# Two-layer hybrid decoder on one core: norm, transposes and router of each tile placed between the halves of the next tile's out-projection, logits token by token

## What was changed

In both mixers VectorE now scales and evicts a tile in turn (before, the scaling of the next tile came ahead of the eviction), and TensorE's in-projection of the first tile begins as soon as the first half of its features is evicted, with later tiles' transposes between its parts. Ahead of the router TensorE runs the first half of the next tile's out-projection after the second half of this one, then this tile's transposes, then the routing of the tile before. The routing matmul has the tokens as its stationary side and writes logits token by token into bank 5, so that the copy of the transposed logits and their transposes are gone. GpSimd issues the first two gathers of each pass straight from `fetch`, without a copy to `fetch_now`, and the counts of `fetch_copied` are two less a pass. The diff, without the hunks that only drop names, adapt counts or give `project_out` the half as an argument:

```diff
...
@@ -546,7 +545,9 @@
                     pool.wait_ge(s.fetch_done, 4 * b + 2)
                     pool.sem_inc(s.pool_turn, 1)
                     for u in range(2):
-                        gather(b, 0, u)
+                        pool.indirect_dma_start(out=xg[u], out_offset=None, in_=xn_dram.rearrange("t (h d) -> (t h) d", h=2),
+                                                in_offset=bass.IndirectOffsetOnAxis(ap=fetch[:, u:u + 1], axis=0),
+                                                bounds_check=2 * TOKENS - 1, oob_is_err=False).then_inc(s.xg_in[u], 16)
                     with pool.Fori(0, N_EXPERTS // 2 - 1) as i:
                         for u in range(2):
 
...
@@ -756,23 +755,23 @@
             dve.wait_ge(gain_ps, 1)
             link(V.tensor_copy(gain[:, :, :], ps[:, 5, 0:4 * CHUNKS].rearrange("p (z c) -> p z c", z=4)))
 
-            def norm(z, before=lambda t: None):
-
-                tok = token_major[z % 2][:, :].rearrange("p (t d) -> p t d", t=TILES)
+            def normed_x(z, t):
+
+                dve.wait_ge(N[z].rstd_done, N[z].base["rstd_done"] + t + 1)
+                V.tensor_scalar(token_major[z % 2][:, D_MODEL * t:D_MODEL * (t + 1)], x_res[:, t, :], sumsq[:, t:t + 1], None, ALU.mult).then_inc(N[z].xn_done, 1)
+
+            def xT_out(z, t):
+
                 tr = feature_major[z % 2][:, :].rearrange("p (c n) -> p c n", c=CHUNKS)
-                for step in range(TILES + 2):
-                    if step < TILES:
-                        before(step)
-                    t = step - 1
-                    if 0 <= t < TILES:
-                        dve.wait_ge(N[z].rstd_done, N[z].base["rstd_done"] + t + 1)
-                        V.tensor_scalar(tok[:, t, :], x_res[:, t, :], sumsq[:, t:t + 1], None, ALU.mult).then_inc(N[z].xn_done, 1)
-                    t = step - 2
-                    if 0 <= t < TILES:
-                        for g in range(2):
-                            dve.wait_ge(N[z].xT_ps, N[z].base["xT_ps"] + 2 * t + g + 1)
-                            V.tensor_tensor(tr[:, 4 * g:4 * g + 4, PARTS * t:PARTS * t + PARTS], ps[:, 6 + g, :].rearrange("p (c n) -> p c n", c=4),
-                                            gain[:, z, 4 * g:4 * g + 4].unsqueeze(2).broadcast_to([PARTS, 4, PARTS]), ALU.mult).then_inc(N[z].xT_done, 1)
+                for g in range(2):
+                    dve.wait_ge(N[z].xT_ps, N[z].base["xT_ps"] + 2 * t + g + 1)
+                    V.tensor_tensor(tr[:, 4 * g:4 * g + 4, PARTS * t:PARTS * t + PARTS], ps[:, 6 + g, :].rearrange("p (c n) -> p c n", c=4),
+                                    gain[:, z, 4 * g:4 * g + 4].unsqueeze(2).broadcast_to([PARTS, 4, PARTS]), ALU.mult).then_inc(N[z].xT_done, 1)
+
+            def norm(z):
+                for t in range(TILES):
+                    normed_x(z, t)
+                    xT_out(z, t)
 
             def heads_of(v):
                 return v.rearrange("p (h d) -> p h d", d=HEAD)
...
@@ -908,10 +907,17 @@
 
             def moe(l):
                 s = L[l]
-                norm(2 * l + 1, lambda t: project_out(l, t))
+                z = 2 * l + 1
+                project_out(l, 0, 0)
+                for t in range(TILES):
+                    project_out(l, t, 1)
+                    normed_x(z, t)
+                    if t < TILES - 1:
+                        project_out(l, t + 1, 0)
+                    xT_out(z, t)
                 dve.wait_ge(s.router_in, 128)
 
-                dve.wait_ge(s.logits_done, 1)
+                dve.wait_ge(s.logits_done, TILES)
                 link(V.tensor_tensor(logit[:, :, :], ps[:, 5, 0:TILES * N_ROUTER].rearrange("p (t n) -> p t n", t=TILES),
                                      b_router[:, :].unsqueeze(1).broadcast_to([PARTS, TILES, N_ROUTER]), ALU.add))
                 lg, le = logit[:, :, 0:N_GROUPS], logit[:, :, N_GROUPS:]
...
@@ -1108,13 +1114,13 @@
                         last = T.transpose(ps[:, 6 + g, PARTS * j:PARTS * j + PARTS], tok[:, t, at:at + PARTS], ident)
                     last.then_inc(N[z].xT_ps, 1)
 
-            def x_by_features(z, t):
-
-                pe.wait_ge(N[z].xT_done, N[z].base["xT_done"] + 2 * t + 2)
-
-            def project(out, src, cols, w, lo, hi):
-
-                for c in range(CHUNKS):
+            def x_by_features(z, t, g=1):
+
+                pe.wait_ge(N[z].xT_done, N[z].base["xT_done"] + 2 * t + g + 1)
+
+            def project(out, src, cols, w, lo, hi, chunks=range(CHUNKS)):
+
+                for c in chunks:
                     last = T.matmul(out, src[:, c, cols], w[:, c, lo:hi], start=c == 0, stop=c == CHUNKS - 1)
                 return last
 
...
@@ -1197,14 +1203,18 @@
                     last.then_inc(m.conv_ps, 1)
                 transpose_x(0, 0)
                 for t in range(TILES):
-                    if t < TILES - 1:
-                        transpose_x(0, t + 1)
-                    x_by_features(0, t)
                     if t == 0:
                         pe.wait_ge(m.w_in_a, 16)
                     if t >= 2:
                         pe.wait_ge(m.idx_raw_done, t - 1)
-                    project(ps[:, t % 2, 0:N_IDX0], hT0, slice(PARTS * t, PARTS * t + PARTS), w_idx, 0, N_IDX0).then_inc(m.idx_ps, 1)
+                    for g in range(2):
+                        x_by_features(0, t, g)
+                        last = project(ps[:, t % 2, 0:N_IDX0], hT0, slice(PARTS * t, PARTS * t + PARTS), w_idx, 0, N_IDX0, range(4 * g, 4 * g + 4))
+                        if t == 0 and g == 0:
+                            transpose_x(0, 1)
+                    last.then_inc(m.idx_ps, 1)
+                    if t + 2 < TILES:
+                        transpose_x(0, t + 2)
                 pe.wait_ge(m.w_in_b, m.base["w_in_b"] + 16)
                 for t in range(TILES):
                     if t >= 2:
@@ -1271,16 +1281,18 @@
                             last = T.transpose(ps[:, 6 + (3 * t + g) % 2, PARTS * j:PARTS * j + PARTS], qk_rot1[:, t % 2, at:at + PARTS], ident)
                         last.then_inc(m.qkT_ps, 1)
                 for t in range(TILES):
-                    if t < TILES - 1:
-                        transpose_x(2, t + 1)
-                    x_by_features(2, t)
                     if t >= 2:
                         pe.wait_ge(m.raw_done, m.base["raw_done"] + t - 1)
                     for g, arrived in enumerate(("w_in_a", "w_in_b", "w_in_c")):
                         if t == 0:
                             pe.wait_ge((m.w_in_a, m.w_in_b, m.w_in_c)[g], m.base[arrived] + 16)
                         hi = min(512 * g + 512, N_QK1)
-                        last = project(ps[:, 3 * (t % 2) + g, 0:hi - 512 * g], hT1, slice(PARTS * t, PARTS * t + PARTS), w_in1, 512 * g, hi)
+                        for half in range(2):
+                            x_by_features(2, t, half)
+                            last = project(ps[:, 3 * (t % 2) + g, 0:hi - 512 * g], hT1, slice(PARTS * t, PARTS * t + PARTS), w_in1, 512 * g, hi,
+                                           range(4 * half, 4 * half + 4))
+                        if t == 0:
+                            transpose_x(2, g + 1)
                     last.then_inc(m.in_ps, 1)
                     if t >= 2:
                         if t == 2:
@@ -1310,25 +1322,21 @@
                         pe.wait_ge(s.router_in, 128)
                     x_by_features(z, t)
                     for c in range(CHUNKS):
-                        last = T.matmul(ps[0:N_ROUTER, 4, PARTS * t:PARTS * t + PARTS], w_router[:, c, :], xnT[:, c, PARTS * t:PARTS * t + PARTS],
+                        last = T.matmul(ps[:, 5, N_ROUTER * t:N_ROUTER * (t + 1)], xnT[:, c, PARTS * t:PARTS * t + PARTS], w_router[:, c, :],
                                         start=c == 0, stop=c == CHUNKS - 1)
-                    last.then_inc(s.logitT_ps, 1)
-
+                    last.then_inc(s.logits_done, 1)
+
+                project_out(l, 0, 0)
                 for t in range(TILES - 1):
-                    project_out(l, t)
-                transpose_x(z, 0)
-                project_out(l, TILES - 1)
-                route(0)
-                transpose_x(z, 1)
-                transpose_x(z, 2)
-                route(1)
-                transpose_x(z, 3)
-                route(2)
-                route(3)
-                pe.wait_ge(s.logitT_done, 1)
-                for t in range(TILES):
-                    last = T.transpose(ps[:, 5, N_ROUTER * t:N_ROUTER * (t + 1)], logitT[:, PARTS * t:PARTS * t + PARTS], ident[0:N_ROUTER, 0:N_ROUTER])
-                last.then_inc(s.logits_done, 1)
+                    project_out(l, t, 1)
+                    project_out(l, t + 1, 0)
+                    transpose_x(z, t)
+                    if t:
+                        route(t - 1)
+                project_out(l, TILES - 1, 1)
+                route(TILES - 2)
+                transpose_x(z, TILES - 1)
+                route(TILES - 1)
```

(31 more changed lines are left out.)

## The computation

```python
x = x + mixer(rms_norm(x)) @ w_out            # layer 0: gated conv and sparse attention; layer 1: dilated attention
xt = rms_norm(x, ffn_norm)
p_group = softmax(xt @ w_rg + b_rg)           # 4 groups, the best one is taken
le = einsum('nd,gde->nge', xt, w_re) + b_re   # 8 experts in each group, the best two of the chosen group
pe_top, e_sel = top_k(softmax(le_sel), 2)
gates = pg_top * pe_top / sum(pe_top)
h = silu(xb @ w_gate[e]) * (xb @ w_up[e])     # D_EXPERT = 512, 32 experts a layer
y[token] += gate * (h @ w_down[e])
x = x + y
```

## The kernel as it stood

| | before |
|---|---|
| median of 3 runs | 1529.31 us (1528.75 to 1532.29) |
| the profiled execution: its time | 1529.59 us |
| its span in the trace | 1527.8 us |
| TensorE busy | 1428.8 us, 94% |
| VectorE busy | 617.9 us, 40% |
| ScalarE / GpSimd busy | 318.3 us, 21% / 192.0 us, 13% |
| DMA queue of the weights, share of 16 engines | 70.1% |
| mean granted TensorE clock | 0.977 |

### Its profile

One profiled execution on the slowest core, in us unless ns is written; L12 is line 12 of the kernel. 1 busy time (PEld: TensorE's weight loads), 2 busy tenths in 40 slices (PEclk: granted clock), 3 DMA queues, 4 the chain that ended last, 5 costly groups with the idle time before them and its releaser, 6 DMA issues.

```text
span 1527.8 us, 22421 instructions
## 1 busy us (share of the span) xinstructions
PE 1428.8 (94%) x8621; PEld 782.1 (51%) x8683; DVE 617.9 (40%) x1251; ACT 318.3 (21%) x669; POOL 192.0 (13%) x257
## 2 busy tenths in 40 slices
PE   6999999599999999999989899996999999999996
PEld 4644554454554555555445666453555555455453
DVE  3389331524334334334333556124334333333333
ACT  2120430111211211211211266100211211211120
POOL 2435200101001001000013500001000000000100
PEclk9999999799999999999999989997999999999999
DMA  8120440599999999999910150426999999999994
GB/s 311 71 82 0 169 166 28 204 404 419 419 418 421 419 419 421 420 419 421 409 42 1 72 209 2 176 108 278 406 419 419 418 420 421 419 420 421 420 421 170
DMA packets 82160, 446.84 MB, mean 292 GB/s; under 512 B 20338, under 2 KB 21394, under 8 KB 32944
## 3 DMA queue, kind: packets, MB, share of 16 engines
q1 hardware_dynamic: 76976, 437.54, 70.1%
q0 software_dynamic: 5120, 8.41, 1.5%
HBM read 448.01 MB, written 6.29 MB: 297 GB/s over the span
## 4 chain that ended last, share of the span: by engine, by line
PE 88%; DVE 5%; POOL 2%; issue 2%; ACT 1%; DMA 1%; SPq 0%; DVEq 0%; POOLq 0%; ACTq 0%
PE ps L1363 30%; PE ps L1421 15%; PE ps L1118 13%; PE ps L1385 10%; PE ps L1196 5%; PE ps L1346 2%; PE ps L1142 2%; PE ps L1132 2%; PE ps L1155 2%; DVE x_res L1003 2%; PE ps L1373 1%; PE ps L1108 1%; PE ps L1313 1%; POOL head_ss L462 1%; PE ps L1166 1%
## 5 line engine op out<-in xcount | busy, mean ns | idle before, releaser
L1363 PE MATMUL ps<-ring,buf 128*64 128x256 f32 x2816 | 326.0, 384 | 1.8 <-DVE buf L977 1.8
L1363 PEld LDWEIGHTS ps<-ring,buf 128*64 128x64 f32 x2816 | 200.3, 138 | 116.3 <-issue 24.8
L1118 PE MATMUL ps<-w_mix,buf 128*128 128x512 f32 (+3 forms) x704 | 248.8, 514 | 0.0
L1385 PE MATMUL ps<-buf 128*128 128x512 bf16 x706 | 177.6, 386 | 19.7 <-issue 9.5
L1118 PEld LDWEIGHTS ps<-w_mix,buf 128*128 128x128 f32 x704 | 134.1, 192 | 109.1 <-issue 91.7
L1003 DVE TENSOR_TENSOR x_res<-x_res,ps 128x512 f32<-128x512 f32 x256 | 170.9, 687 | 41.1 <-PE ps L1385 40.1
L1421 PE MATMUL ps<-ring,buf 128*64 128x512 f32 x704 | 155.9, 595 | 3.9 <-issue 3.8
L987 DVE TENSOR_TENSOR buf<-buf,ps 128x256 f32<-128x256 f32 x64 | 27.0, 421 | 318.5 <-PE ps L1363 318.5
L1363 PE MATMUL ps<-w_mix,buf 128*64 128x256 f32 x1280 | 146.5, 381 | 0.0
L1385 PEld LDWEIGHTS ps<-buf 128*128 128x128 bf16 x768 | 61.1, 98 | 123.3 <-DVE x_res L1003 47.5
L1363 PEld LDWEIGHTS ps<-w_mix,buf 128*64 128x64 f32 x1280 | 90.2, 137 | 51.9 <-issue 9.8
(11 more groups left out here) (152 smaller groups left out, 1150.9 us busy)
## 6 DMA issues: line engine op xcount, KB each, us to landing
ring<-in_w_gate_dram SPq DMA_DIRECT2D x44, 2048.0 KB, 26.1
ring<-in_w_up_dram SPq DMA_DIRECT2D x44, 2048.0 KB, 23.6
ring<-in_w_down_dram SPq DMA_DIRECT2D x44, 2048.0 KB, 26.4
w_mix<-in_w_gate_dram SPq DMA_DIRECT2D x20, 2048.0 KB, 24.3
w_mix<-in_w_up_dram SPq DMA_DIRECT2D x20, 2048.0 KB, 23.3
w_mix<-in_w_down_dram SPq DMA_DIRECT2D x20, 2048.0 KB, 28.1
w_mix<-in_w_out_dram SPq DMA_DIRECT2D x2, 4096.0 KB, 13.0
ring<-in_w_in_dram SPq DMA_DIRECT2D x1, 6144.0 KB, 27.1
```

Source lines behind the costliest of these rows:

```text
L1118: last = T.matmul(out, src[:, c, cols], w[:, c, lo:hi], start=c == 0, stop=c == CHUNKS - 1)
L1363: last = T.matmul(ps[CAP * hf:CAP * hf + CAP, 1 + part, 0:256], x_c, w[:, c, 256 * hf:256 * hf + 256], start=c == 0, stop=c == CHUNKS - 1)
L1385: last = T.matmul(ps[:, 6 + n % 2, :], token_hot[:, t, :], y_part[:, j, 512 * hf:512 * hf + 512], start=j == 0, stop=j == 2)
```

## Timing with the edit

New time over old: 0.9959, so close to no change.

The kernel after takes 1524.08 us (median of 11 runs, 1521.7 to 1526.9) against 1530.02 us before (11 runs, 1527.1 to 1533.29): a ratio of 0.9959, with a 95% interval of 0.9948 to 0.9970. That is 5.9 us less.

The account below looks back on a forecast made before the run. In the expert stages TensorE is busy for 295 of 300 us and DMA carries 419 GB/s, so earlier shifts move the end equally. Sum: -4.5 - 5.5 + 3 = -7 us, 1522.3 us, range 1517.5 to 1526.5.

Parts of the forecast that it names:

- The router fronts: Ahead of the router, both layers: the new order looks worse, +1.5 us a layer, +3 us in both.
- what is won ahead of an expert stage is kept to the end: Expert stages: their stream starts once the first weight part is used up, so earlier shifts move the end by the same amount.
- The start of layer 0: Layer 0's first projection: with tile 0 evicted first and the projection in halves, it begins near 10.5, not 16.3: about -4.5 us.
- Layer 1: Start of layer 1: all transposes lie within tile 0's projection and TensorE alone binds: about -5.5 us.
- Routing a tile: Router front: one tile's routing costs 2.2 us against 1.91, in a condition given as +2 us a layer.
- The added waiting: Router front, around tile 3 after the last half of the out-projection: some 2.5 us more of bare waiting.
- the late slot loads could touch the first gather: Router front: later loads of three extra slots may touch the first gather; with logits at 3.5 us a tile, +6 a layer.

## Looking back

### Why the forecast was right, and where a term was off

The forecast was 1522.3 us, 7 us less than before, and 1524.08 us was measured, 5.9 us less. The main cause of the gain is what the change does in the two mixers, ahead of their attention: with only that put back the kernel took 1533.75 us, 9.7 us more than the kernel after. The router fronts, after which the change is named, lose time: with the mixers put back and the fronts changed, the kernel was 3.7 us slower than the kernel before (2.9 to 7.7 by the 95% interval).

- That what is won ahead of an expert stage is kept to the end was right from the end of the first weight part on. From there to the last down-projection all kernels took 449.6 to 453.1 us, whatever came ahead. The first part itself was left out of the sum: it took 5.0 to 6.6 us, as the granted clock came back to 2.4 GHz sooner or later in it, and can give back part of what was won.
- The start of layer 0 was said to gain 4.5 us, as VectorE evicts tile 0 before it scales tile 1 and TensorE begins the index projection at about 10.5 us. It began at 10.55 us instead of 16.30, 5.8 us earlier. The out-projection of that layer began 3.9 us earlier (209.2 against 213.1), and by the difference of two kernels (1533.75 us with both mixers put back, 1528.97 with layer 1's alone) the start is worth 4.8 us. So of the earlier start 1.9 us by the two traces, or 1.0 by the medians, are lost again within the mixer; the forecast had 1.3.
- Layer 1 was said to gain 5.5 us, as tile 3's transposes come while tile 0 is projected (its features reached VectorE at 798.61 us instead of 815.95) and the chain of norm and rotation no longer makes TensorE wait. The wait of 4.26 us fell to 0.30, and putting layer 1's mixer back cost 4.9 us and brought the wait back (4.27). With TensorE's order put back and VectorE's kept, the kernel took 9.0 us more than the kernel after: the new order of one engine alone is worse than the old pair.
- The router fronts were said to lose 3 us together; they lose 3.7. The sign and the size held, but the sizes inside it didn't. Routing a tile was put at 2.2 us with 128 columns to load and 36 to stream; at the full clock it took 1.87 to 1.95, about the 1.87 to 1.94 of before. The added waiting was put at 2.5 us a layer and came to 2.1 (1.62 and 0.94 us, against 0.44 before). What the forecast missed is the clock: it had counted TensorE's waits for tile 3 as bare waits, but the granted clock fell to 1.2 GHz behind them, and tile 3's routing took 3.63 us, 1.7 more than at the full clock. That these misses nearly cancelled is luck.
- That the 3.63 us are the clock is shown: with the two waits filled by matmuls that nobody reads, the clock stayed at 2.4 GHz and the same routing took 1.98 us, though that kernel as a whole took 1527.13 us, 3.0 more than the kernel after. That the waits are what brings the clock down isn't: in another kernel with the same filling it fell while TensorE was busy for all of 4.00 us, and the routing took 3.43 us.
- The order is what loses there. With only the order of the front put back, and the direct logits and gather kept, the kernel took 1519.02 us, 5.1 us under the kernel after, and the stretch from the out-projection to the first expert matmul fell from 87.4 and 87.1 us to 83.4 and 83.2. Before the change that stretch was 85.5 and 85.3, so the direct logits and gather are worth 2 us a layer, and the interleaving costs 3.9. In the old order the transposes and routings of tiles 0 to 2 ran while tile 3's norm was on its way through ScalarE, GpSimd and VectorE; the new one did them earlier, where TensorE had no wait to fill: it was busy for 56.00 of 56.02 us of the out-projection before and for 61.33 of 61.34 after. Of the 3.9 us a layer some 0.9 went back in the experts' first part (5.8 and 6.0 us instead of 5.0).
- That the late slot loads could touch the first gather was named as a risk. In the kernel after they didn't: the gather took 3.08 us, against 3.05 before, and was issued just as they ended. It took 4.81 us where tile 3's routing had been made short by keeping TensorE busy, and the gather was issued 1.8 us earlier. Holding one load back gave 3.03 us, but in a run whose gather was late for another reason, so this cause is argued from the rows and not isolated.

The Trainium skill, in "TensorE: Matmul & The Clock Gate", section "What's actually happening", has the same two clocks and says that the length of the slow stretch at a kernel's start varies from run to run of the same kernel. No run here shows that, as each kernel has one trace. What the rows show is near it: the same filling matmuls in two kernels left tile 3's routing at 1.98 us in one and 3.43 in the other, and the experts' first part took between 5.0 and 6.6 us in sixteen readings (eight kernels, two layers). So a difference of 1 to 2 us between two single traces need not come from what was changed.

### What to carry to other kernels

Work that fills another engine's latency is worth most right in front of the last piece that everything waits for; moved earlier, into a stretch where the engine is full anyway, it costs the same time and leaves the wait bare. Where VectorE serves TensorE in a chain of tiles, change the order on both engines together, and look first for a late small item that gates a long chain, as tile 3's features did here for 17 us. And ask of every wait on TensorE what the clock does behind it.

### What the runs showed of the hardware that was not expected

- The granted clock can fall while TensorE is busy: 0.57 over 4.00 us of which it was busy 4.00, with fp32 matmuls of 36 columns and 128x128 transposes, after 2.80 us at 1.00 with 2.74 busy.
- With the two waits of the router front left bare, the routing behind them took 3.63 or 3.64 us in eight readings of eight; with them filled it took 1.98 and 1.97 us in one kernel and 3.43 us in both layers of another.
- An fp32 matmul with 128 columns to load and 36 to stream costs about as much as one with 36 to load and 128 to stream: in the chain, 3.51 us for the last two tiles' routing with the router's order put back, against 3.63 us before.
- Between the ready row numbers and the issue of the first gather lay 1.39 us with GpSimd's copy (292.07 to 293.46) and 0.96 us without it (290.49 to 291.45), though the copy itself was 0.25 us long.
